# Fetching a unit's rows and adding its sums by indirect transfers, with blocks pipelined over the change of unit

**Trace summary.** The page is one execution under the profiler, slowest core; times in us unless marked ns, Lnnn a source line. Parts: engine busy times, 40 slices in busy tenths (PEclk is TensorE's granted clock), DMA queues, the critical chain, the costliest instruction groups (busy, mean ns, idle before and its releaser), DMA issues.

```text
span 2244.2 us, 31466 instructions
## 1 busy us (share of the span) xinstructions
PE 2124.0 (95%) x9970; PEld 1717.6 (77%) x9970; DVE 1746.2 (78%) x2351; ACT 1434.7 (64%) x1928; POOL 63.2 (3%) x66
## 2 busy tenths in 40 slices
PE   8998998998997999999997999999999999999998
PEld 7975776865776887887774787878788787878786
DVE  4765888755988756555765998989898998989897
ACT  5662775453774644444542887878787887878785
POOL 0000000000000000111110000000000000000000
PEclk9998999997999999999998999999999999999999
DMA  6315884333983446542341798989899898989895
GB/s 254 132 71 223 324 332 168 125 125 138 367 317 124 169 169 258 220 171 87 136 169 57 311 372 327 373 319 375 318 381 364 336 372 321 376 324 373 316 383 210
DMA packets 81400, 577.11 MB, mean 257 GB/s; under 512 B 9392, under 2 KB 9392, under 8 KB 12848
## 3 DMA queue, kind: packets, MB, share of 16 engines
q1 hardware_dynamic: 79744, 570.40, 65.3%
q0 software_dynamic: 1584, 5.77, 0.8%
HBM read 575.08 MB, written 1.05 MB: 257 GB/s over the span
## 4 chain that ended last, share of the span: by engine, by line
PE 78%; DVE 11%; issue 5%; ACT 4%; DMA 1%; DVEq 0%; POOL 0%; ACTq 0%; SPq 0%; POOLq 0%
PE bank L480 22%; PE bank L482 22%; PE bank L481 22%; PE bank L940 2%; PE bank L1413 2%; DVE h L1772 1%; PE bank L1379 1%; PE bank L604 1%; DVE gu_lo L1720 1%; PE bank L2807 1%; DVE dn_lo L1720 1%; DVE pj_lo L517 1%; DVE small L376 1%; ACT gu_hi L1548 1%; ACT dn_hi L1556 1%
## 5 line engine op out<-in xcount | busy, mean ns | idle before, releaser
L1720 DVE TENSOR_TENSOR gu_lo<-ffw_gu,gu_hi 128x1024 fp32r<-128x1024 f32 x620 | 753.3, 1234 | 85.6 <-ACT gu_hi L1548 70.9
L1548 ACT CAST gu_hi<-ffw_gu 128x1024 fp32r<-128x1024 f32 x620 | 648.1, 1052 | 97.7 <-PE bank L482 72.9
L480 PE MATMUL bank<-gu_hi,xg_lo 128*128 128x512 f32 x1152 | 461.8, 401 | 4.6 <-DVE xg_lo L1720 4.6
L482 PE MATMUL bank<-gu_hi,xg_hi 128*128 128x512 f32 x1152 | 451.7, 392 | 0.0
L481 PE MATMUL bank<-gu_lo,xg_hi 128*128 128x512 f32 x1152 | 450.9, 391 | 0.0
L1720 DVE TENSOR_TENSOR dn_lo<-ffw_d,dn_hi 128x1024 fp32r<-128x1024 f32 x299 | 364.7, 1229 | 57.3 <-ACT dn_hi L1556 47.8
L1556 ACT CAST dn_hi<-ffw_d 128x1024 fp32r<-128x1024 f32 x310 | 325.3, 1055 | 95.1 <-PE bank L482 91.3
L480 PE MATMUL bank<-dn_hi,hidt_lo 128*128 128x512 f32 x664 | 264.9, 399 | 27.6 <-DVE hidt_lo L1720 27.6
L482 PE MATMUL bank<-dn_hi,hidt_hi 128*128 128x512 f32 x664 | 259.2, 390 | 0.0
L481 PE MATMUL bank<-dn_lo,hidt_hi 128*128 128x512 f32 x664 | 258.9, 390 | 0.0
L480 PEld LDWEIGHTS bank<-gu_hi,xg_lo 128*128 128x128 f32 x1152 | 217.3, 189 | 47.9 <-DVE xg_lo L1720 5.4
(11 more groups left out here) (410 smaller groups left out, 2771.9 us busy)
## 6 DMA issues: line engine op xcount, KB each, us to landing
ffw_gu<-in_gate_up_m SPq DMA_DIRECT2D x288, 1024.0 KB, 6.9
ffw_d<-in_down_m SPq DMA_DIRECT2D x144, 1024.0 KB, 7.6
pieces<-in_pieces SPq DMA_DIRECT2D x70, 1024.0 KB, 7.1
ffw_gu<-in_gate_up_ff SPq DMA_DIRECT2D x22, 1024.0 KB, 6.9
ffw_d<-in_down_ff SPq DMA_DIRECT2D x11, 1024.0 KB, 9.0
pieces<-in_pieces SPq DMA_DIRECT2D x4, 512.0 KB, 8.0
norm_vec<-in_ln_g POOLq DMA_DIRECT2D x4, 512.0 KB, 4.0
norm_vec<-in_ln_b POOLq DMA_DIRECT2D x4, 512.0 KB, 5.4
```

What stands on the lines that cost most here:

```text
L480: nc.tensor.matmul(bank, a_lo, b_hi, start=start, stop=False)
L482: return nc.tensor.matmul(bank, a_hi, b_hi, start=False, stop=stop)
L1548: nc.scalar.copy(gu_hi[:, 2 * k:2 * k + 2, :], ffw_gu[:, blk["slot"], 2 * k:2 * k + 2, :])\
L1720: return V.tensor_tensor(out, x, hi.bitcast(F32), ALU.subtract)
```

**Timings so far.**

| what | value |
|---|---|
| time, median of 3 | 2248.91 us (2248.81 to 2249.03) |
| span of the profiled execution | 2244.2 us |
| TensorE matmul busy | 2124.0 us (95%) |
| TensorE weight load busy | 1717.6 us (77%) |
| VectorE busy | 1746.2 us (78%) |
| ScalarE busy | 1434.7 us (64%) |
| GpSimd busy | 63.2 us (3%) |
| transferred | 577.11 MB, mean 257 GB/s |

**Task.**

```python
def _hier_moe(x, w_group, b_group, w_expert, b_expert, w_gate, w_up, w_down):
    ...
    for e in range(MOE_EXPERTS):                      # 16, of width 256, in 4 groups
        hid = jax.nn.silu(t @ w_gate[e]) * (t @ w_up[e])
        y = y + gate[:, e:e + 1] * (hid @ w_down[e])

def _moe_swiglu(h, w_router, w_gate, w_up, w_down):
    ...
    for e in range(N_EXPERTS):                        # 8, of width 3584, two per token
        y = _swiglu(h, w_gate[e], w_up[e], w_down[e])
        out = out + gates[..., e:e + 1].astype(h.dtype) * y
```

**Change tried.** The tokens' rows and the running sums now also lie in DRAM (`token_rows`, `token_sums`). In each stage's first unit VectorE computes a slot number for each token and choice; GpSimd writes a record (token number, gates) to that slot of a table in DRAM and reads the table back, so that each unit has the row numbers of its 128 slots in one column. The rows of every unit but the first are fetched by an indirect transfer into `row_x`; the sums of every unit but the last are copied by ScalarE to `unit_sums` and added to `token_sums` by an indirect transfer. TensorE still gathers for the first unit and spreads for the last. The split rows have two buffers instead of one (`xg`), and the first block of a unit is a step like all others, with the last block of the unit before as its predecessor.

```diff
+    RECORD = 8
+    UNITS = {"m0": MOE_GRP, "m1": MOE_GRP, "m2": MOE2_E}
+    SLOTS_MOVED, SUMS_MOVED, moves = {}, {}, 5
+    for t, n in UNITS.items():
+        SLOTS_MOVED[t] = moves + 2 + (4 if t == "m2" else 2) + 1
+        SUMS_MOVED[t] = moves = SLOTS_MOVED[t] + n
+    CONST_ALL = 4
+    token_rows = nc.dram_tensor("token_rows", (S + P, D), F32, kind="Internal").ap()
+    token_sums = nc.dram_tensor("token_sums", (S + P, D), F32, kind="Internal").ap()
+    slot_table = {t: nc.dram_tensor(f"slot_table_{t}", (S * n, RECORD), F32, kind="Internal").ap() for t, n in UNITS.items()}
+    slots = sb("slots", [P, MOE2_E, RECORD])
+    empty_slots = sb("empty_slots", [P, MOE2_E, RECORD])
+    record = sb("record", [P, T, 2, RECORD])
+    slot_index = sb("slot_index", [P, T, 2], I32)
...
+    def scratch_gpsimd(pool):
+
+        pool.wait_ge(sem("const_filled"), CONST_ALL)
+        pool.wait_ge(sem("pj_split"), 8)
+        g = nc.gpsimd
+        for t, n in UNITS.items():
+            g.dma_start(slot_table[t][0:P * n].rearrange("(s u) w -> s u w", u=n), empty_slots[:, 0:n, :])\
+                .then_inc(sem("scratch_moved"), 16)
+        g.dma_start(token_rows[S:].rearrange("s (a b) -> s a b", b=P), over(mask_causal[:, 1, :], 1, D // P))\
+            .then_inc(sem("scratch_moved"), 16)
+        g.dma_start(token_sums[S:].rearrange("s (a b) -> s a b", b=P), over(mask_causal[:, 1, :], 1, D // P))\
+            .then_inc(sem("scratch_moved"), 16)
+
+    def routed_gpsimd(pool, t):
+
+        g, r, q0, n = nc.gpsimd, ROUTER[t], FFS[t][2], UNITS[t]
+        choices = 1 if FFR[t] else 2
+
+        def by_tile(ap):
+            return ap[0:S].rearrange("(j p) d -> p j d", p=P)
+
+        def slot_rows(u):
+            return bass.IndirectOffsetOnAxis(ap=slots.bitcast(U32)[:, u, 0:1], axis=0)
+
+        def gather(u):
+            pool.wait_ge(sem("rows_turned"), 2 * (q0 + u))
+            g.indirect_dma_start(out=row_x, out_offset=None, in_=token_rows, in_offset=slot_rows(u))\
+                .then_inc(sem("rows_fetched"), 16)
+
+        def add_sums(u):
+            pool.wait_ge(sem("sums_copied"), q0 - r + u + 1)
+            g.indirect_dma_start(out=token_sums, out_offset=slot_rows(u), in_=unit_sums, in_offset=None, compute_op=ALU.add)\
+                .then_inc(sem("scratch_moved"), 16)
+            pool.wait_ge(sem("scratch_moved"), 16 * (SLOTS_MOVED[t] + u + 1))
+        if r == 0:
+            pool.wait_ge(sem("scratch_moved"), 16 * 5)
+        if t == "m2":
+            pool.wait_ge(sem("normed"), T)
+        g.dma_start(by_tile(token_rows), normed if t == "m2" else h).then_inc(sem("scratch_moved"), 16)
+        if t != "m2":
+            pool.wait_ge(sem("h_scaled"), r + 1)
+        g.dma_start(by_tile(token_sums), h if t == "m2" else scaled).then_inc(sem("scratch_moved"), 16)
+        pool.wait_ge(sem("route_flag"), 2 * r + 2)
+        for j in range(T):
+            for c in range(choices):
+                to = bass.IndirectOffsetOnAxis(ap=slot_index.bitcast(U32)[:, j, c:c + 1], axis=0)
+                g.indirect_dma_start(out=slot_table[t], out_offset=to, in_=record[:, j, c, :], in_offset=None)\
+                    .then_inc(sem("scratch_moved"), 16)
+        pool.wait_ge(sem("scratch_moved"), 16 * (SLOTS_MOVED[t] - 1))
+        g.dma_start(slots[:, 0:n, :], slot_table[t][0:P * n].rearrange("(s u) w -> s u w", u=n))\
+            .then_inc(sem("scratch_moved"), 16)
+        pool.wait_ge(sem("scratch_moved"), 16 * SLOTS_MOVED[t])
+        gather(1)
+        for u in range(n - 1):
+            if u + 2 < n:
+                gather(u + 2)
+            add_sums(u)
+        g.dma_start(h, by_tile(token_sums)).then_inc(sem("scratch_moved"), 16)
...
+    scaled, unit_sums = normed, arena[:, carved[0]:carved[0] + D]
...
+    xg = [(parts_at(f"xg{i}_hi", at, DC, P), parts_at(f"xg{i}_lo", at + 4 * DC * P, DC, P)) for i, at in enumerate((xt_at, tok_at))]
...
+        if n == 4:
+            for side in range(2):
+                unit(side, side, False)
+        else:
+            with eng.Fori(0, n // 2 - 1) as v:
+                for side in range(2):
+                    unit(2 * v + side, side, False)
+        for side in range(2):
+            unit(n - 2 + side, side, side == 1)
...
-    def rows_turn_tensor(pe, q):
+    def rows_turn_tensor(pe, t, u):
 
         for c in range(DC):
             if c == 0:
-                pe.wait_ge(sem("row_x_ready"), 2 * q + 2)
+                if isinstance(u, int) and u == 0:
+                    pe.wait_ge(sem("row_x_ready"), 2 * ROUTER[t] + 2)
+                else:
+                    pe.wait_ge(sem("rows_fetched"), 16 * (FFS[t][2] - ROUTER[t] + u))
             last = nc.tensor.transpose(psum[5 + c // 4][:, (c % 4) * P:(c % 4 + 1) * P],
                                        row_x.rearrange("t (p c) -> t c p", c=DC)[:, c, :], ident)
             if c % 4 == 3:
                 last.then_inc(sem("rows_turned"), 1)
...
-        def first_step(u, q, scatter):
-            pe.wait_ge(sem("rows_split"), 2 * q + 2)
-            st = make_step(t, u, 0, 0)
-            for pair in range(2):
-                gate_up_tensor(pe, st, x, pair)
-                if scatter:
-                    scatter_tensor(pe, q - 1, pair, (5, 6))
-
-        def permute(q):
-            pe.wait_ge(sem("gate_picked"), q + 1)
-            permute_tensor(pe, sem("permuted"))
-
-        def unit(u, final):
+        def x_of(side):
+            hi, lo = xg[side]
+            return lambda c: (hi[:, c, :], lo[:, c, :])
+
+        def unit(u, side, final):
             q = q0 + u
+            x = x_of(side)
 
             def step(st, prev, following):
                 gate_up_tensor(pe, st, x, 0)
                 turn_tensor(pe, prev)
+                if following is None and not final:
+                    rows_turn_tensor(pe, t, u + 1)
                 gate_up_tensor(pe, st, x, 1)
-                if following is not None:
+                if following is not None or not final:
                     down_tensor(pe, prev)
                     return
-                if not final:
-                    gather_tensor(pe, q + 1)
-                    pe.wait_ge(sem("pickr_ready"), q + 1)
-                    permute(q + 1)
+                pe.wait_ge(sem("pick_ready"), 2 * ROUTER[t] + 2)
+                pick_turn_tensor().then_inc(sem("permuted"), 1)
                 down_tensor(pe, prev, fs=(0,))
                 turn_tensor(pe, st)
                 down_tensor(pe, prev, fs=(1,))
             last = middle(pe, t, u, step, True)
-            if not final:
-                rows_turn_tensor(pe, q + 1)
+            if final:
+                down_tensor(pe, last, True)
+                scatter_tensor(pe, t, 0, (5, 6))
+                scatter_tensor(pe, t, 1, (2, 7))
+                return
+            st, x = make_step(t, u + 1, 0, 0), x_of(1 - side)
+            pe.wait_ge(sem("rows_split"), 2 * (q + 1) + 2)
+            gate_up_tensor(pe, st, x, 0)
+            turn_tensor(pe, last)
+            gate_up_tensor(pe, st, x, 1)
             down_tensor(pe, last, True)
-            if not final:
-                first_step(u + 1, q + 1, True)
-            else:
-                scatter_tensor(pe, q, 0, (5, 6))
-                scatter_tensor(pe, q, 1, (2, 7))
         pe.wait_ge(sem("tok_ready"), T * (ROUTER[t] + 1))
-        gather_tensor(pe, q0)
-        rows_turn_tensor(pe, q0)
-        first_step(0, q0, False)
+        gather_tensor(pe, t)
+        rows_turn_tensor(pe, t, 0)
+        pe.wait_ge(sem("rows_split"), 2 * q0 + 2)
+        st = make_step(t, 0, 0, 0)
+        for pair in range(2):
+            gate_up_tensor(pe, st, x_of(0), pair)
         pe.wait_ge(sem("first_gates"), ROUTER[t] + 1)
-        permute(q0)
+        permute_tensor(pe, sem("permuted"))
...
+    def sums_copy_scalar(act, t, u, last):
+
+        act.wait_ge(sem("scratch_moved"), 16 * (u + SLOTS_MOVED[t]))
+        act.wait_ge(sem("down_piece"), DOWN_PIECES * (last["s"] + 1) + DOWN_USED)
+        for half in range(2):
+            ins = nc.scalar.copy(unit_sums[:, half * 512:(half + 1) * 512], psum[3 + half])
+        ins.then_inc(sem("sums_copied"), 1)
+
...
             last = middle(dve, t, u, step)
-            if not final:
-                row_gate_vector(dve, q + 1, s0 + nb * (u + 1))
-                rows_lo_vector(dve, q + 1)
-            sums_lo_vector(dve, q)
             if final:
-                sums_add_vector(dve, q, 0)
-                sums_add_vector(dve, q, 1, (2, 7))
-            else:
-                begin(make_step(t, u + 1, 0, 0), make_step(t, u + 1, 0, 1), q + 1)
-        begin(make_step(t, 0, 0, 0), make_step(t, 0, 0, 1), q0)
+                sums_lo_vector(dve, t)
+                sums_add_vector(dve, t, 0, (5, 6))
+                sums_add_vector(dve, t, 1, (2, 7))
+                return
+            row_gate_vector(dve, t, u + 1, s0 + nb * (u + 1))
+            dve.wait_ge(sem("rowgate_ready"), q + 2)
```

(181 more changed lines are left out.)

24 lines of the change are left out of this document (10 added, 14 removed).

**After the run.** Change in run time: -2.6%.

The kernel with the change takes 2191.65 us (median of 4, 2191.04 to 2193.10) against 2248.97 us before: a ratio of 0.974, with a 95% interval of 0.9729 to 0.9752, or 57.3 us less. The profiled execution took 2193.1 us, with a span of 2191.0 us; before it was 2244.2 us. The two spans differ by 53.2 us, and that is the sum which the traces have to explain (4 us less than the medians differ by: the profiled execution of after was the slowest of its four, and that of before is shorter than all twelve spans of before that were taken beside the experiments, 2246.6 to 2251.9 us).

The account below looks back on a forecast made before the run. The prediction took TensorE to bound the kernel in the routed stages, also through the change of unit. From 2249 us it took 65 us for the changes and added 9 us for slot records: 2193 us, between 2172 and 2226 us.

Parts of the forecast that it names:

- TensorE bounds the change of unit: Routed stages, between units: a change costs 7.15 us extra, nearly all of it work on TensorE.
- The gain of a change: At each of 13 changes of unit: gather, permutation and scatter go, about 5 us each, 65 us in all.
- a second microsecond: At a change of unit: 1.05 us allowed for copies crowding ScalarE and VectorE in one block, besides 1.05 us of transposes.
- The pipelined order: At a change of unit: the next unit's first block runs as any other; given no size of its own.
- The slot records: First unit of each stage: some ten small VectorE operations, under 4 us in a stage, 9 us for three.
- its case for a loss: Indirect transfers take about 30 us each; six four-block-unit changes lose 26 us each, 156 us, ending near 2350 us; slower: 0.10.
- The traffic: Per unit, half a megabyte fetched and half a megabyte added, on transfer engines already 0.96 busy; nothing deducted.

**Why the prediction was right in its sum, and where its terms were off.**

The prediction was 2193 us, and 2191.65 was measured. The mechanism held, but three terms were off, and they cancelled: that the sum came within 1.4 us is luck. Below, a change of unit is judged by three blocks (of 256 hidden columns each) around it; its surplus is what they take beyond the 25.23 us of three steady blocks.

- **The main cause.** The prediction said that TensorE bounds the change of unit, so that the matmuls that gather the next rows, permute, and scatter the sums are paid in full there. This held, and it is the main cause of the 57.3 us: with that work alone put back, as matmuls whose result nobody reads, the kernel took 2244.6 us, 53.0 us more than the changed kernel, about 4.1 us in each of 13 changes.
- **The gain of a change was mis-sized.** It was put at 5 us, 65 us in all. Measured, a change's surplus fell from a mean of 7.46 us to 0.91, which is 6.55 us and 85.2 us in all. It was sized from one change, at 7.15 us the one of m2 with the smallest surplus; and a second microsecond was allowed for copies crowded into one block. They cost nothing: the 0.91 us left are no more than the eight transposes' 1.05.
- **The pipelined order** was lumped into that term. By itself it is worth about 25.7 us: with the old order alone put back a change took 1.8 to 2.2 us more. The kernel lost only 13.9 us by it, since the first fetch no longer came too late. The matmuls and the order make 6.1 of the 6.55 us; no run puts the rest to a cause.
- **The slot records were mis-sized.** These ten small VectorE operations (fewer in m0 and m1) compute, in each stage's first unit, which token goes to which slot. They were put at 9 us, with a bound of 4 us in a stage. The third block of each stage's first unit came 13.8 us later by them: in m2 2.1 us of VectorE, and a gap of 1.4 us behind it, delayed a hidden block, TensorE waited 4.89 us instead of 1.66, and it then ran at half clock for 5 us, 6.1 us in all. With the first fetch early, leaving the records out kept the clock at 1.00, and the three blocks came 14.3 us sooner.
- **The wait for the first fetch was not in the sum.** The prediction asked whether a fetch and an add fit into a unit's time, and supposed 30 us for each in its case for a loss. They do fit, as a fetch landed a median of 6.8 us after its issue, and at the end of m0 and m1 GpSimd waited 9.0 and 10.2 us for the last add. The prediction did not add up the chain of record write, table read and fetch in the first unit, 22.1 us in m0, for which the first units of m0 and m1 are too short: 11.4 us. With that fetch issued early, by fixed row numbers, the kernel took 2180.8 us, 10.8 us less.
- **The traffic** was deducted with nothing, and that held for the rate: blocks of m2 still follow at 8.41 us, and the transfers reached 421 GB/s.

So some 20 us of gain that was not counted, and about 16 us of cost that was not counted either (4.8 for the records, 11.4 for the first fetch), left the sum close to where it was. In the two profiled executions, whose spans differ by 53.2 us and not by 57.3, some 7 us more of loss remain that no run puts to a cause; 4.7 of them lie ahead of the first routed block, in a stretch that varied by as much between kernels that do the same work there.

**What to carry to other kernels.**

A matmul that only moves rows costs its full time where TensorE is the bound (4.1 us a change here), so moving the rows by transfers paid even with 24 MB more traffic, as each fetch and add had a unit's time to land. Look at the first round apart from the steady state: a chain of dependent transfers (here three, 22 us) has to fit ahead of its first use, and a pipelined order moves that use earlier. A short delay on another engine, put just ahead of what TensorE waits for, is to be priced with the clock that TensorE loses in the wait, where the wait grows as it did here, from 1.66 to 4.89 us.

**What was not expected of the hardware.**

After a wait of 4.89 us, TensorE's granted clock was 0.50 for some 5 us and its 512-column matmuls started 0.43 us apart instead of 0.23, so that about 2 us of work on VectorE, with a gap of 1.4 us behind it, cost 6.1 us; after the wait of 1.66 us at the same place before, they started 0.23 us apart at once. In m0 GpSimd waited 5.09 us for each of two small steps while the weights streamed: two writes of records, 4 KB each, and a read of 16 KB.
